# Sixty-four experts' gate and up products: four-pass float32 matmuls replaced by three products of rounded parts and remainders

## The chip, the cores and the metric

The kernel runs on one core of one Trainium2 chip. The metric is the device time of one execution in microseconds (us), from the program's start to its end; lower is better. Engines are named as in the profile: PE (matrix products), PEld (its weight loads), DVE (elementwise), ACT (activations and copies), POOL (here mostly indirect transfers), SP (issues transfers).

## The reference, cut to what matters

One layer of a hybrid encoder, 512 positions, width 1024, all in float32: an input projection into gMLP and mLSTM branches, two mixing projections, an output projection, a layer norm; then a mixture of experts, a gated embedding and a second layer norm. The change lies in the mixture alone:

```python
scores = sigmoid(xb @ w_router)                     # 128-position block, 64 experts
# keep 4 of 8 groups, then the top 8 experts of each position; weights scaled by 2.5
hg = einsum('td,edf->tef', xb, w_gate_e)            # w_gate_e: 64 x 1024 x 256
hu = einsum('td,edf->tef', xb, w_up_e)              # w_up_e:   64 x 1024 x 256
hid = silu(hg) * hu * combine[..., None]
routed = einsum('tef,efd->td', hid, w_down_e)       # w_down_e: 64 x 256 x 1024
out = routed + (silu(xb @ w_gate_s) * (xb @ w_up_s)) @ w_down_s
```

Each expert has 3 MB of float32 weights, so 192 MB pass through the core once. On average 64 of the 512 positions choose an expert (512 x 8 / 64); the kernel makes room for 128 and would run a second pass over all experts only if one of them were chosen more often. In this input it is not.

## The kernel before, in words

Every engine has one program, and they meet only in semaphores. Up to about 600 us the program computes the mixer, the first layer norm and the routing. Its big products are written as three single-pass products: ACT rounds a tile to the reduced type (float32r) with a copy, DVE subtracts to get the remainder (also float32r), and PE multiplies high by high, high by low and low by high (`product`, L1534 to L1539).

Then 64 experts go by in order (`experts_in_order`, L70: four written out, then a loop with four per turn; expert u uses slot j = u mod 4). Their products are plain float32. For expert u the engines do this, in the order of their programs:

- SP (`weights_of_pass`, L488): four gate/up buffers `gu` of 16 KB per partition and four down buffers `dn` of 8 KB. It waits for `gu_done` of expert u, issues the gate and the up load of expert u+4 (L463), waits for `dn_done` of expert u, and issues the down load of u+4 (L467). Gate and up are interleaved in the buffer, [k][gate 256, up 256], so each runs in pieces of 1 KB. The wait for `dn_done` comes while PE is already in the next expert, so the gate/up loads leave SP right behind the down load before them.
- PE (`expert`, L1835): 8 matmuls of 128x512 with `xgT` as the stationary tile (L1840, 16 records of two passes each), four small ones that make the token list of expert u+2 (L1795), 8 transposes of the gathered rows of expert u+1 (L1803), the down products of expert u-1 (`down`, L1831, 8 records), and 2 transposes of `hid` (L1852).
- ACT: silu of the gate half (L945), half of the copy of the transposed rows (L931), half of the copy of the down result (L941), the copy of `hidT` (L950).
- DVE: the one-hot of expert u+2 (L1352), `hid` = up x silu x weight (L1422), the list of u+2 (`list_of`, L1355 to L1368), the other half of the transposed rows (L1377), the other half of the down result (L1415), the row numbers for the scatter (L1372).
- POOL: gathers the rows of expert u+2 from memory (L653) as soon as its list is ready and `xg` is free, then scatters the result rows of expert u-1 (L666). These go through a transfer queue of their own, on the same 16 DMA engines as SP's loads.

In front of the loop DVE reads out a gate product (L1384), ACT takes its sigmoid (L924), POOL multiplies (L640) and DVE adds the result to the residual (`add_embedding`, L1390); PE starts expert 0 meanwhile. After the loop come the shared expert and the second layer norm.

## Time and profile before

| | |
|---|---|
| median of 3 runs | 1474.83 us (1471.09 to 1476.88) |
| the profiled execution | 1472.95 us, its span 1471.2 us |
| PE busy | 1388.1 us, 94% |
| DVE, ACT, POOL busy | 542.1 (37%), 345.5 (23%), 191.9 us (13%) |
| moved by DMA | 319.15 MB, mean 217 GB/s |
| granted TensorE clock, mean | 0.974 |

The span is the time between the first and the last instruction; the execution's own time is 1.75 us longer. The experts fill the stretch from about 611 to 1360 us, half of the span; in the page's 40 slices that is the part in which PE's digit is 9, DVE's is 2, ACT's is 1 and DMA's is 9. A share of busy time says how full an engine is, not that it sets the pace: for that one asks what its instructions waited for. PE's records overlap, since matmuls are pipelined, so the distance between two starts is what one matmul costs, not its own duration.

### The profile page before, as it was taken

How to read it: one execution, taken by the hardware profiler on the slowest of the kernel's cores; microseconds unless marked ns; L12 is line 12 of the kernel's file. 1: busy time of each engine (PE TensorE's matmuls, PEld its weight loads, DVE VectorE, ACT ScalarE, POOL GpSimd, SP SyncE). 2: the span in 40 equal slices, each digit the busy share in tenths (PEclk: the TensorE clock that was granted, in tenths of full speed). 3: DMA queues.
4: the chain of work that ended last, by engine and by line, in shares of the span. 5: the costliest groups of instructions: out<-in, count | busy, mean ns of one | idle time of the engine just before them, and what ended most of it. 6: DMA issues, size and time to landing. Idle time of an engine off the chain costs nothing.

```text
span 1471.2 us, 15806 instructions
## 1 busy us (share of the span) xinstructions
PE 1388.1 (94%) x5357; PEld 894.9 (61%) x5357; DVE 542.1 (37%) x1219; ACT 345.5 (23%) x526; POOL 191.9 (13%) x196
## 2 busy tenths in 40 slices
PE   6999999999999899899999999999999999999771
PEld 5887787777888788644544444544444544444661
DVE  4333444243344465622222222222222222222398
ACT  4312433422343223111111111111111111111311
POOL 2000003000000014211111111111111111111100
PEclk9999999999999999999999999999999999999886
DMA  6232120312334244699999999999998999992861
GB/s 230 86 103 69 57 86 29 114 58 86 114 100 165 86 143 146 218 350 338 327 318 307 311 308 321 309 325 315 311 310 292 313 321 317 324 324 94 327 265 57
DMA packets 197094, 319.15 MB, mean 217 GB/s; under 512 B 16232, under 2 KB 150976, under 8 KB 188480
## 3 DMA queue, kind: packets, MB, share of 16 engines
q1 hardware_dynamic: 172416, 273.69, 54.7%
q0 software_dynamic: 18784, 33.63, 6.3%
q10 hardware_dynamic: 5856, 11.34, 2.2%
q8 instruction: 22, 0.36, 0.1%
q14 instruction: 16, 0.13, 0.0%
HBM read 314.40 MB, written 38.80 MB: 240 GB/s over the span
## 4 chain that ended last, share of the span: by engine, by line
PE 88%; DVE 8%; issue 2%; ACT 1%; DMA 0%; POOL 0%; DVEq 0%; ACTq 0%; POOLq 0%
PE ps L1840 30%; PE aux L1831 15%; PE ps L1537 11%; PE ps L1538 11%; PE ps L1539 11%; PE ps L1803 4%; DVE yt L1463 2%; PE ps L1723 1%; PE aux L1852 1%; DVE state L1099 1%; PE aux L1617 1%; PE aux L1684 0%; PE aux L1619 0%; PE aux L1618 0%; DMA xg<-x_rows,ixg 0%
## 5 line engine op out<-in xcount | busy, mean ns | idle before, releaser
L1840 PE MATMUL ps<-gu,xgT 128*128 128x512 f32 x1024 | 451.9, 594 | 1.6 <-ACT xgT L931 1.6
L1840 PEld LDWEIGHTS ps<-gu,xgT 128*128 128x128 f32 x1024 | 190.7, 191 | 217.3 <-issue 215.4
L1831 PE MATMUL aux<-dn,hidT 128*128 128x512 f32 x512 | 230.4, 593 | 0.8 <-ACT hidT L950 0.8
L1422 DVE SCALAR_TENSOR_TENSOR hid<-ps,cw,sg 128x256 f32<-128x256 f32 x64 | 31.0, 484 | 396.6 <-PE ps L1840 396.6
L997 DVE TENSOR_TENSOR w_l<-raw,w_h 128x2048 fp32r<-128x2048 f32 x41 | 94.0, 2292 | 194.1 <-ACT w_h L703 194.1
L1831 PEld LDWEIGHTS aux<-dn,hidT 128*128 128x128 f32 x512 | 92.4, 191 | 92.8 <-issue 91.8
L703 ACT ACTIVATE w_h<-raw 128x2048 fp32r<-128x2048 f32 x48 | 91.7, 1915 | 190.0 <-PE ps L1539 174.7
L653 POOL DMA_INDIRECT xg<-x_rows,ixg x66 | 67.5, 1023 | 469.8 <-issue 350.1
L945 ACT ACTIVATE sg<-ps 128x256 f32<-128x256 f32 x64 | 24.6, 385 | 398.7 <-PE ps L1840 398.7
L1537 PE MATMUL ps<-xT_h,w_h 128*128 128x512 f32 x256 | 100.8, 394 | 1.0 <-DVE w_l L997 1.0
L1538 PE MATMUL ps<-xT_l,w_h 128*128 128x512 f32 x256 | 100.0, 391 | 0.0
L1539 PE MATMUL ps<-xT_h,w_l 128*128 128x512 f32 x256 | 99.9, 390 | 0.0
L1415 DVE COPY y_sb<-aux 128x512 f32<-128x512 f32 x64 | 44.3, 692 | 149.5 <-PE aux L1831 149.5
L666 POOL DMA_INDIRECT y_rows<-y_sb,ixs x64 | 64.7, 1011 | 168.6 <-DVE y_sb L1415 168.3
L941 ACT ACTIVATE y_sb<-aux 128x512 f32<-128x512 f32 x64 | 38.2, 597 | 185.1 <-PE aux L1831 185.1
L1537 PE MATMUL ps<-w_h,xT_h 128*128 128x512 f32 x192 | 75.7, 394 | 0.0
L1538 PE MATMUL ps<-w_l,xT_h 128*128 128x512 f32 x192 | 75.4, 393 | 0.0
L1539 PE MATMUL ps<-w_h,xT_l 128*128 128x512 f32 x192 | 75.2, 392 | 0.0
L1803 PE MATMUL ps<-ident,xg 128*128 128x128 f32 x520 | 73.9, 285 | 1.1 <-DVE sgp L1384 0.8
L1803 PEld LDWEIGHTS ps<-ident,xg 128*128 128x128 f32 x520 | 62.8, 193 | 1.6 <-DVE sgp L1384 1.2
L1537 PEld LDWEIGHTS ps<-xT_h,w_h 128*128 128x128 f32 x256 | 48.3, 189 | 11.2 <-DVE w_l L997 1.4
L1539 PEld LDWEIGHTS ps<-xT_h,w_l 128*128 128x128 f32 x256 | 48.3, 189 | 10.2
(310 smaller groups left out, 1715.4 us busy)
## 6 DMA issues: line engine op xcount, KB each, us to landing
gu<-in_w_gate_e SPq DMA_DIRECT2D x64, 1024.0 KB, 9.9
gu<-in_w_up_e SPq DMA_DIRECT2D x64, 1024.0 KB, 12.3
dn<-in_w_down_e SPq DMA_DIRECT2D x64, 1024.0 KB, 7.2
raw<-in_w_in SPq DMA_DIRECT2D x28, 1024.0 KB, 5.0
yt<-y_rows SPq DMA_DIRECT2D x3, 4096.0 KB, 16.0
raw<-in_w_pa SPq DMA_DIRECT2D x4, 1024.0 KB, 5.1
raw<-in_w_pb SPq DMA_DIRECT2D x4, 1024.0 KB, 5.0
raw<-in_w_out SPq DMA_DIRECT2D x4, 1024.0 KB, 5.0
```

What stands on the lines that cost most here:

```text
L653: pool.indirect_dma_start(xg[n][:, :], None, x1_rows, bass.IndirectOffsetOnAxis(ixg[q][:, 0:1], 0), bounds_check=last_token, oob_is_err=Fa ...
L666: pool.indirect_dma_start(y_rows, bass.IndirectOffsetOnAxis(ixs[j][:, 0:1], 0), y_sb[j % 2][:, :], None, bounds_check=last_row, oob_is_err ...
L703: nc.scalar.activation(w_h[s][:, :, :], raw[s][:, :, :], ACT.Copy).then_inc(hi_ready, 1)
L941: nc.scalar.activation(y_sb[n][:, 0:W], aux[:, 2, :], ACT.Copy).then_inc(y_act, 1)
L997: TT(w_l[s][:, :, :], raw[s][:, :, :], w_h[s][:, :, :].bitcast(F32), ALU.subtract).then_inc(lo_ready, 1)
L1415: nc.vector.tensor_copy(y_sb[n][:, W:2 * W], aux[:, 3, :]).then_inc(y_dve, 1)
L1537: mm(bank, a_h, b_h, start=first, stop=False)
L1538: mm(bank, a_h, b_l, start=False, stop=False)
L1539: return mm(bank, a_l, b_h, start=False, stop=last)
L1803: ins = nc.tensor.transpose(ps[:, k // HK, (k % HK) * P:(k % HK + 1) * P], xg[n][:, k:D:NK], ident[:, :])
L1831: ins = mm(aux[:, 2 + c, :], hidT[:, k, :], dn[j][:, k, c * W:(c + 1) * W], start=(k == 0), stop=(k == 1))
L1840: ins = mm(ps[:, 2, :], xgT[j % 2][:, k, :], gu[j][:, k, :], start=(k == 0), stop=(k == NK - 1))
```

## The change

- The gate/up product of each expert is made by `product`: 8 chunks of three float32r matmuls, 24 in all, where 8 float32 matmuls were. Gate and up lie in separate halves of the buffer, [gate or up][k][256], and each load is one contiguous 8 KB run per partition on both sides.
- ACT rounds the weights of expert u+1 (`high`, two halves of 128x2048) ahead of the silu of expert u; DVE subtracts (`low`, two halves of 128x2048, written over the float32 weights) ahead of `hid` of expert u. There are two `gu_h` buffers, and three `gu` and `dn` buffers in place of four.
- The transposed rows are rounded by ACT in one piece of 128x1024 (`xgt_hi`) and their remainder is taken by DVE (`xgt_lo`), after the list of expert u+2. There is one pair `xgT_h`, `xgT_l` where there were two `xgT`.
- ACT alone copies the down result out (128x1024); DVE no longer does.
- Lists and row numbers have six slots, and the loop has six experts per turn (three in front, the last behind it).
- Ahead of expert 0, DVE adds the embedding before it takes the first remainders, and ACT waits for the end of the gate product before it rounds.

```diff
+        at_gu = (at_r4, at_raw, at_split[1])
+        gu = [sb(f"gu{b}", [P, 2, NK, DE], F32, at) for b, at in enumerate(at_gu)]
+        gu_l = [sb(f"gu_l{b}", [P, 2, NK, DE], F32R, at) for b, at in enumerate(at_gu)]
+        gu_h = [sb(f"gu_h{m}", [P, 2, NK, DE], F32R, at) for m, at in enumerate((at_split[0], at_r5))]
+        xgT_h = sb("xgT_h", [P, NK, P], F32R, 24 * KB)
+        xgT_l = sb("xgT_l", [P, NK, P], F32R, 28 * KB)
...
+                    sp.dma_start(gu[b][:, n, :, :].rearrange("p k f -> p (k f)"),
+                                 A[w][bass.ds(e, 1)].rearrange("o (p k) f -> p (o k f)", k=NK)).then_inc(gu_landed[b], 16)
...
+                def next_load(e, s):
+                    wait_in_loop(gu_done, ps_no * NEXP + e - 2)
+                    gu_load(e, s % 3)
+                    wait_in_loop(dn_done, ps_no * NEXP + e - 2)
+                    dn_load(e, s % 3)
...
+                def high(e, s, i):
+                    act.wait_ge(gu_landed[s % 3], ps_no * (32 * turns(s % 3, 3)) + 32 * (among(s, i, 3) + 1))
+                    if s >= 2:
+                        act.wait_ge(gu_done, E0 + e - 1)
+                    for n in range(2):
+                        at = slice(n * HK, (n + 1) * HK)
+                        nc.scalar.activation(gu_h[s % 2][:, :, at, :], gu[s % 3][:, :, at, :], ACT.Copy).then_inc(gu_high, 1)
+
+                def rows_out(v, s, i):
                     act.wait_ge(dn_done, E0 + v + 1)
...
+                    nc.scalar.activation(y_sb[s % 2][:, :], aux[:, 2:4, :].rearrange("p c n -> p (c n)"),
+                                         ACT.Copy).then_inc(y_ready_x, 1)
+
+                def expert(u, s, i):
+                    if s == 0 and first:
+                        act.wait_ge(wp_added, NT)
+                    if s < NEXP - 1:
+                        high(u + 1, s + 1, i)
                     act.wait_ge(gu_done, E0 + u + 1)
                     nc.scalar.activation(sg[:, :], ps[:, 2, 0:DE], ACT.Silu).then_inc(silu_ready, 1)
-                    xgt_copy((j + 1) % 2, T0 + u + 2)
-                    if j or not isinstance(u, int):
-                        rows_out(u - 1, (j - 1) % 2, 32 * r + 16 * ((j - 1) // 2))
+                    xgt_hi(T0 + u + 2)
+                    if s:
+                        rows_out(u - 1, s - 1, i)
...
+            def xgt_lo(count):
+                dve.wait_ge(xgt_high, count)
+                TT(xgT_l[:, :, :], ps[:, 0:2, :].rearrange("p b (k s) -> p (b k) s", k=HK), xgT_h[:, :, :].bitcast(F32),
+                   ALU.subtract).then_inc(xgt_low, 1)
...
+                def low(e, s):
+                    for n in range(2):
+                        dve.wait_ge(gu_high, 2 * (E0 + e) + n + 1)
+                        at = slice(n * HK, (n + 1) * HK)
+                        TT(gu_l[s % 3][:, :, at, :], gu[s % 3][:, :, at, :], gu_h[s % 2][:, :, at, :].bitcast(F32),
+                           ALU.subtract).then_inc(gu_low, 1)
...
+                def expert(u, s, i):
+                    onehot_of(s % 2, u + 2, L0 + u + 1)
+                    if s < NEXP - 1:
+                        low(u + 1, s + 1)
                     dve.wait_ge(gu_done, E0 + u + 1)
                     dve.wait_ge(silu_ready, E0 + u + 1)
                     dve.wait_ge(list_ready, L0 + u + 1)
+                    STT(hid[:, :], ps[:, 2, DE:2 * DE], cw[s % 6][:, :], sg[:, :], ALU.mult, ALU.mult).then_inc(hid_ready, 1)
+                    list_of((s + 2) % 6, L0 + u + 3)
+                    xgt_lo(T0 + u + 2)
...
                 def expert(u, s, i):
-                    pe.wait_ge(xgt_act, T0 + u + 1)
-                    pe.wait_ge(xgt_dve, T0 + u + 1)
-                    pe.wait_ge(gu_landed[j], 32 * (W0 + r + 1))
-                    for k in range(NK):
-                        ins = mm(ps[:, 2, :], xgT[j % 2][:, k, :], gu[j][:, k, :], start=(k == 0), stop=(k == NK - 1))
+                    pe.wait_ge(xgt_high, T0 + u + 1)
+                    pe.wait_ge(xgt_low, T0 + u + 1)
+                    both = ps[:, 2, :].rearrange("p (a f) -> p a f", a=2)
+                    for n in range(2):
+                        pe.wait_ge(gu_low, 2 * (E0 + u) + n + 1)
+                        for k in range(n * HK, (n + 1) * HK):
+                            ins = product(both, ((xgT_h[:, k, :], xgT_l[:, k, :]),
+                                                 (gu_h[s % 2][:, :, k, :], gu_l[s % 3][:, :, k, :])), k, 0, k == 0, k == NK - 1)
                     ins.then_inc(gu_done, 1)
```

## Rows read from the trace of the kernel before

**Rows 1.** The page's part 1: busy us, share of span, instructions per engine.

```profile
PE 1388.1 (94%) x5357; PEld 894.9 (61%) x5357; DVE 542.1 (37%) x1219; ACT 345.5 (23%) x526; POOL 191.9 (13%) x196
```

**Rows 2.** Windows: stretch, its us, busy by engine, granted clock, DMA share, GB/s.

```profile
1100.00:1200.00 100.00, 100.00 (x332) 49.95 (x331) 25.07 (x94) 15.57 (x34) 17.22 (x17) 1.00 0.92 308
1380.00:1388.00 8.00, 8.00 (x37) 6.60 (x37) 3.58 (x3) 4.06 (x4) 0.00 (x0) 1.00 1.00 413
```

**Rows 3.** Waits, 700 to 1300 us: engine and line, releaser, total us, times, longest.

```profile
DVE hid L1422 <- PE ps L1840: 322.7, 52, 6.2
ACT sg L945 <- PE ps L1840: 315.3, 51, 6.2
```

**Rows 4.** Chain of waits, experts near the end: start us, us, what.

```profile
1331.46 6.87 PE ps L1840 x16
...
1339.41 3.44 PE aux L1831 x8
```

**Rows 5.** Timeline of one expert: start us, us, engine line op, idle before.

```profile
954.78 0.39 ACT L945 ACTIVATE sg<-ps 128x256 f32<-128x256 f32 x1 [6.14 <-PE ps L1840]
955.26 0.48 DVE L1422 SCALAR_TENSOR_TENSOR hid<-ps,cw,sg 128x256 f32<-128x256 f32 x1 [6.13 <-PE ps L1840]
...
956.32 0.68 DVE L1377 COPY xgT<-ps 128x512 f32<-128x512 f32 x1
...
957.15 1.02 POOL L653 DMA_INDIRECT xg<-x_rows,ixg  x1 [6.85 <-issue]
...
959.29 0.60 ACT L941 ACTIVATE y_sb<-aux 128x512 f32<-128x512 f32 x1 [2.84 <-PE aux L1831]
...
959.31 7.03 PE L1840 MATMUL ps<-gu,xgT 128*128 128x512 f32 x16
...
959.78 0.38 ACT L950 ACTIVATE hidT<-aux 128x256 f32<-128x256 f32 x1
...
960.73 0.67 SPq L463 DMA_DIRECT2D gu<-in_w_up_e  x1
```

**Rows 6.** Timeline of the input projection's reduced-precision products, 200 to 204 us.

```profile
199.88 0.39 PE L1537 MATMUL ps<-xT_h,w_h 128*128 128x512 f32 x1
...
200.56 0.39 PE L1537 MATMUL ps<-xT_h,w_h 128*128 128x512 f32 x1
```

**Rows 7.** Timeline after the last expert: two roundings, two remainders, DVE's last step.

```profile
1342.91 7.03 PE L1840 MATMUL ps<-gu,xgT 128*128 128x512 f32 x16
...
1363.06 0.06 DVE L1445 MEMSET mark<- 128x1 f32 x1 [3.13 <-issue]
1363.15 3.71 ACT L703 ACTIVATE w_h<-raw 128x2048 fp32r<-128x2048 f32 x2 [2.43 <-DVE mark L1445]
1365.09 4.49 DVE L1451 TENSOR_TENSOR w_l<-raw,w_h 128x2048 fp32r<-128x2048 f32 x2 [1.98 <-ACT w_h L703]
```

**Rows 8.** The page part 6: up loads, count, KB each, median us from issue to landing.

```profile
gu<-in_w_up_e SPq DMA_DIRECT2D x64, 1024.0 KB, 12.3
```

**Rows 9.** The gathers' line, L653: instructions, and their time to landing.

```profile
L653 POOL DMA_INDIRECT xg<-x_rows,ixg x66: 997/1016/1416, 604.6 to 1352.3; - x66
...
DMA to landing us min/median/max: 2.1/5.5/7.8
```

**Rows 10.** The scatters' line, L666: time to landing.

```profile
DMA to landing us min/median/max: 3.2/7.8/9.9
```

**Rows 11.** Timeline of the first experts, 606 to 640 us.

```profile
608.48 4.94 POOL L640 TENSOR_TENSOR sgp<-sgp,emb 128x512 f32<-128x512 f32 x4
...
609.48 0.63 ACT L924 ACTIVATE sgp<-sgp 128x512 f32<-128x512 f32 x1 [0.27 <-DVE sgp L1384]
...
611.30 4.48 DVE L1390 SCALAR_TENSOR_TENSOR xres<-xres,sgp 128x512 f32<-128x512 f32 x4
...
611.48 8.80 PE L1840 MATMUL ps<-gu,xgT 128*128 128x512 f32 x16 [0.83 <-ACT xgT L931]
...
634.33 6.17 PE L1840 MATMUL ps<-gu,xgT 128*128 128x512 f32 x14
```

More of the change, by code:

```diff
@@ L67, in wait_any, with experts_in_order, among, turns @@
         eng.wait_ge(s, value)
-def experts_in_order(eng, expert, n):
-    for u in range(4):
+def experts_in_order(eng, expert):
+    for u in range(3):
         expert(u, u, 0)
-    with eng.Fori(1, n // 4) as i:
-        for j in range(4):
-            expert(4 * i + j, j, i)
+    with eng.Fori(0, (NEXP - 4) // 6) as i:
+        for s in range(3, 9):
+            expert(6 * i + s, s, i)
+    expert(NEXP - 1, NEXP - 1, 0)
+def among(s, i, m):
+    return s // m + (6 // m) * i
+def turns(b, m):
+    return len(range(b, NEXP, m))
 def build(nc, A, out):
@@ L226, in build @@
         hidT = small2("hidT", [P, 2, P])
-        ixg = [small2(f"ixg{n}", [P, 1], U32) for n in range(4)]
-        ixs = [small2(f"ixs{n}", [P, 1], U32) for n in range(4)]
-        cw = [small2(f"cw{n}", [P, 1]) for n in range(4)]
+        ixg = [small2(f"ixg{n}", [P, 1], U32) for n in range(6)]
+        ixs = [small2(f"ixs{n}", [P, 1], U32) for n in range(6)]
+        cw = [small2(f"cw{n}", [P, 1]) for n in range(6)]
         list_parts = small2("list_parts", [P, NLIST])
@@ L237, in build @@
         off2 = small2("off2", [P, NT])
+        dn = [sb(f"dn{b}", [P, 2, D], F32, at) for b, at in enumerate((0, 8 * KB, spot2[0]))]
+        spot2[0] += 8 * KB
         assert ARENA + spot2[0] <= nc.sbuf_usable_end, (ARENA + spot2[0], nc.sbuf_usable_end)
@@ L373, in build @@
         load_ready = sem("load_ready")
-        gu_landed = [sem(f"gu_landed{j}") for j in range(4)]
-        dn_landed = [sem(f"dn_landed{j}") for j in range(4)]
+        gu_landed = [sem(f"gu_landed{b}") for b in range(3)]
+        dn_landed = [sem(f"dn_landed{b}") for b in range(3)]
+        gu_high = sem("gu_high")
+        gu_low = sem("gu_low")
         onehot_ready = sem("onehot_ready")
@@ L935, in experts_of_pass @@
+            def experts_of_pass(ps_no, first=False):
                 T0, E0, S0 = ps_no * (NEXP + 1), ps_no * NEXP, ps_no * (16 * NEXP // 2)
-                def rows_out(v, n, scattered_before):
-                    act.wait_ge(dn_done, E0 + v + 1)
-                    wait_any(act, scattered[n], S0 + scattered_before)
-                    nc.scalar.activation(y_sb[n][:, 0:W], aux[:, 2, :], ACT.Copy).then_inc(y_act, 1)
-                def expert(u, j, r):
+                def high(e, s, i):
[6 more added lines that the diff above has]
+                def rows_out(v, s, i):
+                    act.wait_ge(dn_done, E0 + v + 1)
+                    wait_any(act, scattered[s % 2], S0 + 16 * among(s, i, 2))
+                    nc.scalar.activation(y_sb[s % 2][:, :], aux[:, 2:4, :].rearrange("p c n -> p (c n)"),
[5 more added lines that the diff above has]
+                        high(u + 1, s + 1, i)
@@ L951, in expert @@
                                          ACT.Copy).then_inc(hidt_ready, 1)
-                xgt_copy(0, T0 + 1)
-                experts_in_order(act, expert, NEXP)
-                rows_out(NEXP - 1, 1, 16 * (NEXP // 2 - 1))
-            experts_of_pass(0)
+                if first:
+                    act.wait_ge(slice_done, S + 16)
+                high(0, 0, 0)
+                xgt_hi(T0 + 1)
+                experts_in_order(act, expert)
+                rows_out(NEXP - 1, NEXP - 1, 0)
+            experts_of_pass(0, first=True)
             act.wait_ge(load_ready, 1)
@@ L1841, in expert @@
                     ins.then_inc(gu_done, 1)
                     pe.wait_ge(list_ready, L0 + u + 2)
-                    list_of(j, u + 2, L0 + u + 3)
-                    transposes((j + 1) % 2, R0 + 32 * r + 16 * ((j + 1) // 2) + 16)
-                    if j:
-                        down(u - 1, j - 1, r)
-                    elif not isinstance(u, int):
-                        down(u - 1, 3, r - 1)
+                    list_of(s % 2, u + 2, L0 + u + 3)
+                    transposes((s + 1) % 2, R0 + 16 * (among(s + 1, i, 2) + 1))
@@ L1849, in expert @@
+                    if s:
+                        down(u - 1, s - 1, i)
                     pe.wait_ge(hid_ready, E0 + u + 1)
```

117 lines of the change are left out of this document (42 added, 75 removed).

## The prediction

> **What bounds the kernel now.** I read the page's busy shares first: PE 94%, DVE 37%, ACT 23% [rows 1]. Then a window inside the expert stretch: PE is busy for 100 of 100 us at the full granted clock, DVE 25, ACT 16, while the DMA engines are at 0.92 of their time and move 308 GB/s [rows 2]. So there are two candidates, and the waits separate them. DVE's `hid` and ACT's silu each sit idle some 6.2 us per expert until the gate/up product is done (322.7 us in 52 waits), and no wait of PE for a load is among them [rows 3]. PE's own stream sets the pace. Expert 2's gate/up starts at 634.33 [rows 11], expert 63's at 1342.91 [rows 7]: 61 periods, (1342.91 - 634.33) / 61 = 11.62 us each. In a period the 16 records of gate/up take 6.87 us and the down product 3.44 [rows 4]; the rest, 1.3 us, is list, transposes and the step to the next expert.
>
> **The product.** Where the same kernel uses three single-pass products, three of them start within 200.56 - 199.88 = 0.68 us, 0.227 each [rows 6]. Twenty-four cost 5.44 us in place of 6.87: 1.42 less per expert. PE's stream alone would then need 11.62 - 1.42 = 10.19 us (**PE floor**). The moving operand is now two runs of 256; no row shows that shape at this type, so I take no penalty; a price per matmul of 0.01 us would be 0.24 us per expert.
>
> **What is added beside it.** Rounding: two pieces of 128x2048 took 3.71 us on ACT, 1.86 each. Remainders: two pieces took 4.49 on DVE, 2.25 each [rows 7]. The rows' rounding on ACT and the down copy are 128x1024 from PSUM; 128x512 takes 0.60 and 128x256 0.39 [rows 5], so by the slope 1.0, by doubling 1.2; I take 1.05. The rows' remainder on DVE: 128x512 takes 0.68 [rows 5], so at most 1.36, and I take 1.25. Per expert ACT then does 3.71 + 1.05 + 1.05 + 0.39 + 0.38 = 6.6 us, DVE, whose share was 25 of 100 us or 2.9 us, about 2.9 - 0.69 (down half) - 0.68 + 1.25 + 4.49 = 7.3. Neither engine is full in 10.2 us. What counts is the order in which they can do it, so I follow three chains. Time 0 is the moment at which an expert's gate/up is seen done (954.78, silu starts); then `hid` starts at 0.48, the row copy on DVE at 1.54, the gather is issued at 2.37, the down product is seen done at 4.51, the next gate/up starts at 4.53, the up load is issued at 5.95 [rows 5]. Next gate/up start to its being seen done is 11.62 - 4.53 = 7.09, with the change 5.66.
>
> **Split chain.** Down product seen (4.51), ACT copies it (1.05), copies `hidT` (0.38): 5.94. It rounds the next expert's first half: 7.80. DVE takes both remainders, 2 x 2.25: 12.30. Only then comes `hid` of the expert whose product was done at about 10.2; that lateness of 2 us stays hidden, as PE wants `hid` behind the down product. But list and rows' remainder come behind `hid`: 1.06 + 1.25 gives 14.61, and the next gate/up can start, when PE wants it at 10.19 + 4.53 = 14.72. The chain is then 14.61 + 5.66 = 20.3 us for two experts, 10.1 each. It ties with PE.
>
> **Load chain.** With three buffers the up load of an expert leaves at 5.95 after the product three experts before, and ACT must have it before it rounds. Four buffers hid that. After landing: first rounding 1.86, remainders 4.49, list 1.06, rows' remainder 1.25, product 5.66 = 14.3. Three periods are 5.95 + landing + 14.3. With the landing of before, 12.3 us [rows 8], that is 32.55 / 3 = 10.85. But the loads change shape: 8 KB runs in place of 1 KB. At 0.92 of the DMA time they moved 308 GB/s, 335 at full; when the long contiguous rows of `yt` are loaded (L540), 413 at 1.00 [rows 2]. If all of the landing shrank by 335/413 it would be 10.0 us and the period 10.1; if half of it did, 11.1 and (5.95 + 11.1 + 14.3) / 3 = 10.45. I take the middle, as the gathers and scatters keep their shape. Throughput is no bound: 0.92 x 11.62 = 10.7 us of DMA time per expert at the old rate, 8.7 at the new one.
>
> The Trainium skill, "DMA: Bandwidth & Descriptors", section "Why small descriptors are slow", has a fixed overhead of about 3 cycles beside one cycle per 32 bytes. As an estimate from that page 1 KB costs 35 cycles for 32 and 8 KB 259 for 256, a factor of 0.925: the landing would be 11.4 and the period 10.55, about 6 us on the total. The rates of rows 2 ask for a larger gain than this rule gives; I leave the sum at the rows.
>
> **Gather chain.** The list stands behind the late `hid`, so the gather of two experts ahead is issued later: 12.30 + (957.15 - 955.26 = 1.89) = 14.19 after the reference product [rows 5], which is 4.0 after its own expert's product, not 2.37. Its rows must be there right after the next product, at 10.19 + 0.1: 6.3 us later. The gathers landed in 2.1 / 5.5 / 7.8 us (least, median, most) [rows 9]. If it is late, PE stands before the transposes, the down product moves, and through ACT's rounding the loop closes over two experts: 2 periods = (12.30 - 4.51) + 1.89 + landing + 4.5 = 14.2 + landing. At 5.5 this is 9.8 each (hidden), at 7.8 it is 11.0. Six list slots and the list ahead of the rows' remainder give back 1.25 us of this; behind the remainder it would be 10.5 at the median.
>
> **Period.** Three chains lie at 10.1 to 10.5 and one at 9.8 with a spread; I take **10.45**.
>
> **Ahead of the loop.** Before, expert 0's product started at 611.48, with DVE's additions (611.30 to 615.78) beside it [rows 11]. Now they come first. They wait for POOL, which ends at 613.42, so they end near 614.5; remainders 4.49 to 619.0, rows' remainder 1.25: product 0 starts at 620.3. ACT is no later: sigmoid until 610.11, rounding until 613.8, rows 614.8. PE has then stood for 9.7 us, and the product runs partly at 1.2 GHz, as before, when it took 8.80 in place of 6.87; I give it 7.3. Its end is seen at 627.8; rows' rounding 629.95, remainder 631.2, product 1 until 636.9, and product 2 starts at 636.9 + 4.53 = 641.4 against 634.33: **+7.1 us**, between 5 and 11. What hid the first copies before is gone here, since nothing else is left for PE.
>
> **Behind it.** The last product is 1.42 shorter. DVE no longer copies the last down result, so its closing step, at 1363.06 before, no longer holds up ACT's rounding at 1363.15 [rows 7]; ACT's copy is 0.45 longer. I take 1.5 us of gain, between 0 and 2. The tail behind is the same code.
>
> **Sum.** Against the profiled execution, 1472.95 us (span 1471.2 and 1.75 around it): 1472.95 + 7.1 - 61 x (11.62 - 10.45) - 1.4 - 1.5 = 1472.95 - 67.2, about 1406. That execution is 1.9 us under the median of the three runs; against the median it is 1407.6. I say **1407**.
>
> **The rivals.**
>
> 1. *PE stays the bound, all else hidden*: the loads land in 10 us and the gathers in time. For it: DVE and ACT have 3 us to spare per expert. Against: both other chains touch 10.1 with no slack, and landings scatter. Period 10.19: 1472.95 + 7.1 - 87.2 - 2.9 = 1390.
>
> 2. *The longer runs bring nothing*: landing 12.3, period 10.85, 1472.95 + 7.1 - 47.0 - 2.9 = 1430. For it: a load's landing is mostly time behind the load before it, as all three leave SP together. Against: the rates of rows 2.
>
> 3. *The gathers come too late, and the kernel is slower.* A gather's rows share the 16 engines with SP's loads, whose pieces get eight times as long; each row of 4 KB may wait behind one. The scatters, the same kind of transfer, took 7.8 in the median and 9.9 at most [rows 10]. At 7.8 the period is 11.0 and the time 1439; at 9.9 it is 12.05 and the time 1472.95 + 7.1 + 26.2 - 2.9 = 1503. It decides from a landing of 14.2 + x = 2 x 11.55, x = 8.9 us. For it: the list is later by 1.6 us and the slack of 6.3 lies below the old maximum of 7.8. Against: at the median it has 0.8 us left, and loads that finish sooner leave gaps. The Trainium skill's "DMA: Bandwidth & Descriptors", section "Queues, rings and completion order", says that each engine alternates between the queues one packet at a time; by that rule longer packets on SP's queue do delay the gathers. No row of before can show how much.
>
> 4. *No net change*: a mixture at a period of 11.4 to 11.7, for instance remainders on DVE slowed by POOL; I find no single row for it.
>
> **Chances.** The forecast (1396 to 1420) 0.50; rival 1 0.17; rival 2 0.15; rival 3 0.13, of which 0.04 stay faster; rival 4 0.05. Above 0.5% (7.4 us, about what a measurement of this kernel can tell from no change) faster: 0.50 + 0.17 + 0.15 + 0.04 = 0.86; within it 0.05; slower 0.09. The range reaches from rival 1 less 2 us of start and tail, 1388, to the gather at its old maximum with 3 us of start, 1442; it leaves out the slow end of rival 3 and some of rival 4.
>
> **What the changed profile would show.** The distance between gate/up starts: 10.2 (rival 1), 10.4 to 10.6, 10.85, or 11 and more. Twenty-four product starts 0.227 apart, or the split moving operand costs something. What ends PE's idle time: `xgt_lo` after ACT's rounding waiting for a load (load chain), a gather at the transposes (rival 3), `xgt_lo` alone (split chain). The landing of the up load, 10 to 11.4 or 12.3; of the gathers, 5.5 or above 6.3. Expert 2's product at 641. The prediction is wrong if the period falls outside 10.2 to 10.7, or if the granted clock, 1.00 in the expert stretch [rows 2], falls to the lower level once PE has gaps there.

## The result, and the profile after

Thirteen runs of the changed kernel have a median of 1485.44 us (1474.44 to 1488.25); thirteen of the kernel before, on the same chips, 1474.3 (1467.24 to 1476.98). The ratio estimated from these runs is 1.0064, with a 95% interval of 1.0041 to 1.0087 (the quotient of the two medians is 1.0076): slower, by 0.4 to 0.9%, a small change, but clear of zero. Forecast were 1407 us in a range of 1388 to 1442, and 0.86 for faster: the prediction was wrong in the direction and in the range. The profiled execution of the changed kernel took 1476.65 us (span 1474.9), 9 us under the median of its runs. One execution of the experiment early, its profiled one, was disturbed (1463.9 us, its other three 1433.1 to 1444.2): it is left out of the median, and its profile is not used.

The page of the changed kernel: part 1 (busy us, share, instructions), the head of part 4 (the chain that ended last, by engine and by line), and the up load in part 6.

```profile
PE 1325.0 (90%) x5869; PEld 996.4 (68%) x5869; DVE 818.7 (56%) x1283; ACT 633.3 (43%) x654; POOL 191.2 (13%) x196
...
PE 22%; DMA 19%; issue 10%; DVE 5%; ACT 1%; SPq 0%; ACTq 0%; DVEq 0%; POOLq 0%
...
gu<-in_w_up_e SPq DMA_DIRECT2D x64, 1024.0 KB, 11.6
```

Against [rows 1] PE lost 63 us of work while the span grew by 4, so PE now stands idle for what the products saved. The chain names DMA at 19%. The windows show where (stretch, its us, busy by engine with PE, PEld, DVE, ACT and POOL in this order, granted clock, DMA share, GB/s):

```profile
629.00:640.00 11.00, 9.05 (x45) 7.17 (x42) 7.45 (x12) 5.53 (x6) 1.02 (x1) 0.84 0.59 225
...
660.00:1260.00 600.00, 551.66 (x2389) 381.98 (x2388) 380.35 (x624) 329.56 (x313) 105.15 (x104) 0.97 0.83 317
744.00:748.00 4.00, 0.58 (x9) 0.48 (x7) 3.83 (x9) 0.46 (x2) 0.00 (x0) 1.00 0.90 349
748.00:752.00 4.00, 4.00 (x12) 2.13 (x11) 1.88 (x3) 1.02 (x1) 1.01 (x1) 0.57 0.47 188
752.00:760.00 8.00, 8.00 (x39) 5.91 (x38) 2.99 (x2) 5.29 (x5) 1.01 (x1) 1.00 0.65 220
```

In the expert stretch PE was busy for 100 of 100 us before [rows 2]; now it is idle for 48 of 600, and the clock is granted at 0.97. The waits of 700 to 1300 us name what it stands for (engine, operand and line, what it waited for, us in all, times, longest):

```profile
DVE gu_l L1443 <- ACT gu_h L961: 194.8, 52, 5.7
...
PE ps L1840 <- DMA xg<-x_rows,ixg: 45.8, 26, 3.6
ACT gu_h L961 <- DMA gu<-in_w_up_e: 28.0, 24, 2.4
...
PE ps L1574 <- DVE xgT_l L1411: 3.5, 5, 1.5
```

The waits of `hid` and the silu for the product, 6.2 us each in [rows 3], are gone but for some 0.7 us at the silu; what PE waits for is the gather of the next expert's rows, ahead of the transposes, in half of the experts. The timeline of one expert with a late gather and of one without (start us, us, engine, line, operation, idle before it and what ended it) answers [rows 5]:

```profile
737.67 1.02 POOL L670 DMA_INDIRECT xg<-x_rows,ixg  x1 [7.48 <-DVE cw L1402]
...
744.08 0.38 ACT L976 ACTIVATE sg<-ps 128x256 f32<-128x256 f32 x1
746.76 0.48 DVE L1461 SCALAR_TENSOR_TENSOR hid<-ps,cw,sg 128x256 f32<-128x256 f32 x1
...
747.56 1.40 PE L1840 MATMUL ps<-ident,xg 128*128 128x128 f32 x8 [3.42 <-DMA xg<-x_rows,ixg]
...
748.64 1.01 POOL L670 DMA_INDIRECT xg<-x_rows,ixg  x1 [8.10 <-issue]
...
748.75 5.08 PE L1867 MATMUL aux<-dn,hidT 128*128 128x512 f32 x8
...
951.15 1.14 PE L1840 MATMUL ps<-ident,xg 128*128 128x128 f32 x8
951.23 0.39 ACT L976 ACTIVATE sg<-ps 128x256 f32<-128x256 f32 x1 [0.70 <-PE ps L1576]
...
952.12 3.60 PE L1867 MATMUL aux<-dn,hidT 128*128 128x512 f32 x8
...
953.17 0.47 DVE L1461 SCALAR_TENSOR_TENSOR hid<-ps,cw,sg 128x256 f32<-128x256 f32 x1
...
954.22 1.22 DVE L1411 TENSOR_TENSOR xgT_l<-ps,xgT_h 128x1024 fp32r<-128x1024 f32 x1
...
955.05 1.01 POOL L670 DMA_INDIRECT xg<-x_rows,ixg  x1 [6.60 <-issue]
...
955.71 0.48 PE L1574 MATMUL ps<-gu_h,xgT_h 128*128 128x512 f32 x1
...
956.86 0.39 SPq L481 DMA_DIRECT2D gu<-in_w_up_e  x1
```

The first line is the late gather itself: PE waited for it until 747.56, 9.9 us after its issue. In the first expert, `hid` starts 2.68 us after the silu and the next gather 4.56; in the second 1.94 and 3.82. Over the 61 periods the means are 2.23 and 4.16; before they were 0.48 and 2.37 [rows 5]. After the wait of 3.42 us the clock falls to a mean of 0.57 in 748 to 752, so mostly the 1.2 GHz level: the transposes take 1.40 in place of 1.14 and the down product 5.08 in place of 3.60. The gathers' line and the scatters' last line, against [rows 9, 10]:

```profile
who waited for it (us, times):
  PEld ps L1840: 56.5, 32
  PE ps L1840: 53.5, 31
...
DMA to landing us min/median/max: 2.1/6.4/10.0
```

```profile
DMA to landing us min/median/max: 3.2/9.3/12.1
```

I measured the period as the distance between silu starts. Its mean over 61 is 11.58 us, where 11.62 stood before and 10.45 was forecast. The least, met where nothing is late, is 10.22, and 13 of the 61 lie below 10.3. The start (timeline, 609 to 645 us) answers [rows 11]:

```profile
609.82 5.93 DVE L1425 SCALAR_TENSOR_TENSOR xres<-xres,sgp 128x512 f32<-128x512 f32 x4 [0.41 <-POOL sgp L657]
...
615.67 4.48 DVE L1443 TENSOR_TENSOR gu_l<-gu,gu_h 128x2048 fp32r<-128x2048 f32 x2
...
620.08 1.21 DVE L1411 TENSOR_TENSOR xgT_l<-ps,xgT_h 128x1024 fp32r<-128x1024 f32 x1
...
621.39 0.77 PE L1574 MATMUL ps<-gu_h,xgT_h 128*128 128x512 f32 x1 [10.77 <-DVE xgT_l L1411]
...
632.51 0.76 PE L1574 MATMUL ps<-gu_h,xgT_h 128*128 128x512 f32 x1 [1.95 <-issue]
...
644.23 0.48 PE L1574 MATMUL ps<-gu_h,xgT_h 128*128 128x512 f32 x1
```

By the silus of expert 2 and 63 the span splits in three: the start is 8.6 us later (forecast 7.1 - 1.4 = 5.7), the 61 periods are 2.0 shorter (forecast 71.4), what follows is 2.9 shorter (forecast 1.5). Together +3.7 us, the difference of the two spans.

### The profile page after: what moved, and what is told of

The parts are those of the page before. It is cut to its first block, busy times and chain, and to the rows that moved or that the text cites. A ratio compares the mean times of both kernels' runs of the same rounds, so it can differ in the third digit from the quotient of the medians.

```text
span 1474.9 us, 17143 instructions
## 1 busy us (share of the span) xinstructions
PE 1325.0 (90%) x5869; PEld 996.4 (68%) x5869; DVE 818.7 (56%) x1283; ACT 633.3 (43%) x654; POOL 191.2 (13%) x196
## 4 chain that ended last, share of the span: by engine, by line
PE 22%; DMA 19%; issue 10%; DVE 5%; ACT 1%; SPq 0%; ACTq 0%; DVEq 0%; POOLq 0%
DMA xg<-x_rows,ixg 13%; PE aux L1867 9%; DMA gu<-in_w_up_e 6%; PE ps L1574 3%; PE ps L1575 3%; PE ps L1576 3%; PE ps L1840 3%; DVE yt L1500 2%; DVE stat L1527 0%; PE aux L1889 0%; DVE xres L1524 0%; DVE w_l L1488 0%; DVE xres L1547 0%; ACT gu_h L961 0%; ACT w_h L720 0%
## 5 line engine op out<-in xcount | busy, mean ns | idle before, releaser
L1443 DVE TENSOR_TENSOR gu_l<-gu,gu_h 128x2048 fp32r<-128x2048 f32 x128 | 287.5, 2288 | 233.1 <-ACT gu_h L961 233.1
L961 ACT ACTIVATE gu_h<-gu 128x2048 fp32r<-128x2048 f32 x128 | 238.0, 1910 | 39.5 <-DMA gu<-in_w_up_e 38.0
L1574 PE MATMUL ps<-gu_h,xgT_h 128*128 128x512 f32 x512 | 206.9, 404 | 17.6 <-DVE xgT_l L1411 15.6
L1576 PE MATMUL ps<-gu_h,xgT_l 128*128 128x512 f32 x512 | 201.1, 393 | 0.0
L1575 PE MATMUL ps<-gu_l,xgT_h 128*128 128x512 f32 x512 | 201.0, 393 | 0.0
L1840 PE MATMUL ps<-ident,xg 128*128 128x128 f32 x520 | 78.6, 297 | 54.4 <-DMA xg<-x_rows,ixg 53.5
L1574 PEld LDWEIGHTS ps<-gu_h,xgT_h 128*128 128x128 f32 x512 | 97.6, 191 | 37.9 <-issue 19.2
L1576 PEld LDWEIGHTS ps<-gu_h,xgT_l 128*128 128x128 f32 x512 | 96.9, 189 | 20.9
L1575 PEld LDWEIGHTS ps<-gu_l,xgT_h 128*128 128x128 f32 x512 | 97.2, 190 | 18.6
L948 ACT ACTIVATE xgT_h<-ps 128x1024 fp32r<-128x1024 f32 x65 | 66.5, 1024 | 95.4 <-PE ps L1840 95.4
L1411 DVE TENSOR_TENSOR xgT_l<-ps,xgT_h 128x1024 fp32r<-128x1024 f32 x65 | 79.2, 1219 | 18.8 <-ACT xgT_h L948 18.6
## 6 DMA issues: line engine op xcount, KB each, us to landing
gu<-in_w_up_e SPq DMA_DIRECT2D x64, 1024.0 KB, 11.6
```

The lines of the kernel that those rows point to most:

```text
L948: nc.scalar.activation(xgT_h[:, :, :], ps[:, 0:2, :].rearrange("p b (k s) -> p (b k) s", k=HK), ACT.Copy).then_inc(xgt_high, 1)
L961: nc.scalar.activation(gu_h[s % 2][:, :, at, :], gu[s % 3][:, :, at, :], ACT.Copy).then_inc(gu_high, 1)
L1411: TT(xgT_l[:, :, :], ps[:, 0:2, :].rearrange("p b (k s) -> p (b k) s", k=HK), xgT_h[:, :, :].bitcast(F32), ALU.subtract).then_inc(xgt_low, 1)
L1443: TT(gu_l[s % 3][:, :, at, :], gu[s % 3][:, :, at, :], gu_h[s % 2][:, :, at, :].bitcast(F32), ALU.subtract).then_inc(gu_low, 1)
L1574: mm(bank, a_h, b_h, start=first, stop=False)
L1575: mm(bank, a_h, b_l, start=False, stop=False)
```

## The experiments

My theory after the result (A in the expectations) was that the gathers come late (issued 1.8 us later, landing later), and that each late one costs by itself; behind that I suspected the load chain (C). The rivals: the remainders on DVE (the split chain) set the period whatever the transfers do; or the 8 KB pieces of the loads (B) are the whole loss. The names join what was changed: "after" is the change as made, "es" is early_start, "sp" the earlier gate/up load, "short" 1 KB pieces, "deep" gathers three experts ahead. Each row has the median, the ratio to the kernel before as run beside it with its interval, the mean period, and for 660 to 1260 us the waits of PE for gathers and those of ACT for up loads (us in all, times), and the DMA share:

| kernel | us | ratio | period | PE for gathers | ACT for up loads | DMA |
|---|---|---|---|---|---|---|
| before | 1474 | 1 | 11.62 | 0 | - | 0.93 |
| blong | 1477.5 | 1.0029 [1.0008, 1.0050] | 11.69 | 0 | - | 0.85 |
| as changed | 1485.4 | 1.0064 [1.0041, 1.0087] | 11.58 | 45.5, 26 | 31.6, 26 | 0.83 |
| short | 1471.7 | 0.9994 [0.9962, 1.0026] | 11.41 | 35.7, 31 | 62.0, 48 | 0.93 |
| early | 1438.7 | 0.9763 [0.9711, 0.9815] | - | - | - | - |
| early_start | 1438.5 | 0.9780 [0.9728, 0.9832] | 10.88 | 29.9, 22 | 79.8, 51 | 0.89 |
| after_sp | 1489.9 | 1.0104 [1.0055, 1.0153] | 11.65 | 48.2, 30 | 0 | 0.85 |
| es_sp | 1439.7 | 0.9773 [0.9732, 0.9814] | 10.97 | 33.4, 32 | 0 | 0.89 |
| es_short | 1444.6 | 0.9779 [0.9747, 0.9811] | 11.05 | 25.8, 20 | 106.8, 52 | 0.95 |
| es_sp_short | 1416.5 | 0.9615 [0.9586, 0.9644] | 10.65 | 17.1, 33 | 37.0, 46 | 0.99 |
| after_deep | 1450.4 | 0.9829 [0.9801, 0.9856] | 11.11 | 0 | 86.8, 50 | 0.87 |
| es_deep | 1404.4 | 0.9507 [0.9480, 0.9534] | 10.49 | 0 | 124.0, 55 | 0.91 |
| after_sp_deep | 1398.6 | 0.9473 [0.9440, 0.9505] | 10.24 | 0 | 0 | 0.95 |
| es_sp_deep | 1392.1 | 0.9446 [0.9416, 0.9477] | 10.24 | 0 | 46.6, 31 | 0.94 |
| es_sp_short_deep | 1423.4 | 0.9643 [0.9624, 0.9662] | 10.79 | 0 | 139.6, 49 | 0.98 |

**The list ahead of the second remainder (early).** DVE takes one remainder, `hid`, list and rows' remainder, and then the other remainder.

```diff
                 def expert(u, s, i):
...
                     if s < NEXP - 1:
-                        low(u + 1, s + 1)
+                        low(u + 1, s + 1, range(0, 1))
...
                     xgt_lo(T0 + u + 2)
+                    if s < NEXP - 1:
+                        low(u + 1, s + 1, range(1, 2))
```

> The changed kernel with one thing moved: DVE takes only the first half of the next expert's weight remainder ahead of `hid`, and the second half behind the rows' remainder. So `hid` and the list no longer wait for the second half, and the gather leaves about 2.4 us after the expert's product, not 3.7 to 4.6. Theory A (late gathers): PE stands 53.5 us for gathers only because they are issued too late for the tail of their landing times (up to 10 us against a slack of some 6). With the slack back at 7.9 us these waits fall under 10 us, the lowered clock goes with them, the period falls from 11.58 to 10.2 to 10.4 us and the time to 1395 to 1410 us. Rival B (long load pieces): the gathers land later because the loads' pieces are 8 KB; landings stay at 6.4 median and 10 at most, waits of 15 to 30 us remain, 1415 to 1445 us. Rival C (three buffers): the up load is late for ACT's rounding and paces the loop; that is not touched, the period stays at 11 or more, 1440 to 1480 us.

It took 1438.7 us, 47 less than the change as made, by an order on DVE alone. So the order in which DVE works is on the path, and with it goes more than half of the 78 us between forecast and result. It is not the 1395 to 1410 that the theory of late gathers alone asked for. The edit brings both the gather's issue and the rows' remainder forward, so it does not tell the two chains apart.

**And the embedding behind the first remainders (early_start).**

```diff
                 if not again:
                     gate_read(0)
-                    dve.wait_ge(x1_stored, 16 * NT)
-                    add_embedding(0)
                 low(0, 0)
                 xgt_lo(T0 + 1)
+                if not again:
+                    dve.wait_ge(x1_stored, 16 * NT)
+                    add_embedding(0)
```

> The kernel of the run early, and beside it DVE takes expert 0's remainders ahead of the additions of the embedding, which PE does not need. The first product should start near 617 to 618 us in place of 621.4, so 3 to 4 us less than the run early if the start is on the path; no difference if the second expert waits for the additions in another way (ACT may round expert 1's weights only behind them).

1438.5 us, the same as early: the medians can't tell this part of the start. The profiles show some 4 us: from the issue of the first gather to expert 2's silu it takes 41.2 us here (605.69 to 646.84) and 45.5 in the change as made (604.51 to 649.98), and es_sp_deep against after_sp_deep, below, shows the same, 41.3 against 45.6; the order of the remainders is in this too. In its profile the first remainders took 5.85 us for two beside POOL's work, not 4.48, and the rows' remainder ended at 620.1, 1.2 us sooner than in the change as made, though the first gather had been issued 1.2 us later. Its period is 10.88, `hid` follows the silu by 0.53 and the gather by 2.45. The waits of PE and ACT in 660 to 1260 us:

```profile
ACT gu_h L961 <- DMA gu<-in_w_up_e: 79.8, 51, 3.2
...
PE ps L1843 <- DMA xg<-x_rows,ixg: 29.9, 22, 5.1
```

Gathers issued 1.7 us sooner are still late 22 times, and now ACT waits for the up load in nearly every expert, at a landing of 12.3 us. Both chains are there.

**1 KB pieces in the change (short), 8 KB pieces in the kernel before (blong).** The loads of short keep the old layout in SBUF, `[k][gate, up]`; blong loads as the change does and reads two runs of 256 in the old four-pass product.

```diff
-                    sp.dma_start(gu[b][:, n, :, :].rearrange("p k f -> p (k f)"),
-                                 A[w][bass.ds(e, 1)].rearrange("o (p k) f -> p (o k f)", k=NK)).then_inc(gu_landed[b], 16)
+                    sp.dma_start(gu[b][:, :, n * DE:(n + 1) * DE],
+                                 A[w][bass.ds(e, 1)].rearrange("o (p k) f -> p (o k) f", k=NK)).then_inc(gu_landed[b], 16)
```

> The changed kernel with the old layout of the gate/up buffer, so that each load again runs in pieces of 1 KB; order of work as changed. Rival B (long pieces delay the gathers): gathers land as before, 5.5 us median and about 7.8 at most, PE's waits for them fall from 53.5 to under 25 us, and the time falls to 1430 to 1460 us. Theory A (issue too late, landing times much the same): the gathers' landing moves by under 0.5 us, the waits stay at 40 us or more, and with loads that land 0.5 to 1 us later (12.3 for the up load in place of 11.6) the time is 1475 to 1500 us.

> The kernel before, with nothing changed but the layout of the gate/up buffer, so that its loads run in pieces of 8 KB. PE's stream bounds it, so the time should stay within 0.5% of 1474 us in any theory; what it is for is the landing. Rival B: the gathers' landing rises from 5.5 / 7.8 (median, most) to 6.4 / 10 as in the changed kernel. Theory A: it stays within 0.5 us, as the difference comes from the changed kernel's other timing. The share of DMA time should fall from 0.92 by a tenth or so.

blong is the plain measurement of the disputed cost: its product still takes four passes, so almost nothing waits (one gather in the whole execution, 2.9 us). Its period is 0.07 longer than before; what that is, the two runs in a four-pass product perhaps, I did not isolate. Its gathers, its scatters, and its expert stretch:

```profile
DMA to landing us min/median/max: 2.1/5.2/9.4
```

```profile
DMA to landing us min/median/max: 3.2/9.8/11.0
```

```profile
660.00:1260.00 600.00, 600.00 (x1969) 299.39 (x1968) 157.51 (x572) 96.30 (x208) 105.07 (x104) 1.00 0.85 314
```

The longer pieces take the DMA share from 0.93 to 0.85 at the same 314 to 316 GB/s. They leave the landing of the up load where it was, 12.3 us, and put the slowest gather from 7.8 to 9.4 and the scatters' median from 7.8 to 9.8 [rows 8 to 10]. The gate load's median landing fell, from 9.9 to 9.2, and so did the gathers' median, from 5.5 to 5.2: the pieces lengthen the tail of the gathers and not their median. In the change, 1 KB pieces are 14 us better by the medians (1471.7 against 1485.4) and 0.7%, or 10 us, by the ratios, with the scatters back at 7.5 in the median and 8.9 at most, and the slowest gather at 9.1; but the gathers' median is 7.0, above the 6.4 of the change as made, and not the 5.5 that theory B expected. The pieces are a part of the loss and not the whole of it: short is no faster than the kernel before, where B asked for 1430 to 1460. The Trainium skill, "DMA: Bandwidth & Descriptors", section "Queues, rings and completion order", has each engine serve its queues in turn, one packet at a time; blong's scatters and slowest gathers agree with it, its median gather does not show it. The factor of 0.925 that its section "Why small descriptors are slow" gives is near the share measured, 0.85 / 0.93 = 0.914, but the landing of 11.4 worked out from it was not met: blong's is 12.3.

**Gate and up load issued at the product (after_sp, es_sp).** SP waited for the down product before it issued the next gate/up loads, whose buffer was free since the product. Now they go first. es_sp is early_start with this.

```diff
-                def next_load(e, s):
+                def next_gu(e, s):
                     wait_in_loop(gu_done, ps_no * NEXP + e - 2)
                     gu_load(e, s % 3)
+
+                def next_dn(e, s):
                     wait_in_loop(dn_done, ps_no * NEXP + e - 2)
                     dn_load(e, s % 3)
...
-                        next_load(6 * i + s, s)
+                        next_gu(6 * i + s, s)
+                        next_dn(6 * i + (s - 1), s - 1)
```

> The changed kernel with one thing moved: SP no longer puts the wait for the down product ahead of the next gate/up load, so the gate/up load of an expert leaves when its buffer is free, right after the product three experts before, 4.5 to 6 us sooner; the down load leaves when it did. Theory C (the loads pace ACT): the 38 us in which ACT waits for the up load go, and with them `hid` and the list come 0.5 us sooner on the mean; time 1455 to 1475 us. Theory A (the gathers alone): the order of ACT and DVE still puts the list behind the second remainder, PE still waits 40 us or more for gathers; time within 10 us of the changed kernel, 1475 to 1490. If 2 MB of load right ahead of each gather delay it further, it is slower still, above 1490.

> The run early_start plus the earlier gate/up load of the run after_sp. In early_start ACT waits 85 us for up loads and PE 34 us for gathers. Theory C: the 85 us go and the period falls from 10.9 to 10.4; 1400 to 1420 us. Theory A alone: the waits for loads were off the path, the period stays at 10.8 to 10.9 and the time at 1430 to 1445. If the gathers now stand behind 2 MB of load just issued, their median rises from 6.1 to over 7 and the time stays above 1440.

> The run early_start with the gate/up loads in pieces of 1 KB. Theory B (long pieces lengthen the tail of the gathers): the longest landing falls from 10.5 to about 9, PE's waits for gathers from 34 to under 15 us, the time by 10 to 25 us to 1415 to 1428. If only the lateness of the issue counts, 1435 to 1450, since the loads take a little longer.

> All three together: second remainder last, gate/up load at once, pieces of 1 KB. If each removes a part of its own (list lateness, load lateness, tail of the gathers), PE's floor of 10.23 us per expert is nearly reached: period 10.3, 1395 to 1405 us. If the three share one cause (the DMA engines are full at this pace), it is no faster than the better of es_sp and es_short.

After_sp's waits for up loads are gone, and it is no faster (1489.9 against 1485.4, intervals that overlap). Its one wait of PE in 660 to 1260 us, and its gathers:

```profile
PE ps L1844 <- DMA xg<-x_rows,ixg: 48.2, 30, 2.9
```

```profile
DMA to landing us min/median/max: 2.1/7.8/9.4
```

The loads now leave just ahead of the gather, whose median goes from 6.4 to 7.8. What the load chain gave, the gather chain took. The same with the better DVE order: es_sp (gathers 8.8 in the median) and es_short (1 KB pieces; 6.3, but ACT waits 106.8 us for loads) have ratios within 0.1% of early_start's (medians 1439.7 and 1444.6 against 1438.5). Only the two together, es_sp_short, bring something: 1416.5, period 10.65, short of the 1395 to 1405 expected if each took away a part of its own. So two chains lie side by side, and shortening one lengthens the other or uncovers it.

**Gathers three experts ahead (the four "deep" kernels).** A third row buffer, and the lists and gathers one expert earlier. A gather then has a whole period more to land in.

```diff
+        xg.append(sb("xg2", [P, D], F32, spot2[0]))
...
-                    wait_for((list_ready, ps_no * NU + u + 3), (xgt_done, ps_no * (NEXP + 1) + u + 1))
-                    gather(s % 2, (s + 2) % 6)
+                    wait_for((list_ready, ps_no * NU + u + 4), (xgt_done, ps_no * (NEXP + 1) + u + 1))
+                    gather(s % 3, (s + 3) % 6)
...
-                    onehot_of(s % 2, u + 2, L0 + u + 1)
+                    onehot_of((s + 1) % 2, u + 3, L0 + u + 2)
...
-                    list_of((s + 2) % 6, L0 + u + 3)
+                    list_of((s + 3) % 6, L0 + u + 4)
```

> The changed kernel with its order of work, its loads and its weights' path untouched, but with three row buffers in place of two: lists and gathers run three experts ahead, so that a gather has one period (10 us) more to land. Theory A (the late gathers are what ate the gain): PE's waits for gathers, 53.5 us, go to nothing, the lowered clock behind them goes too, and what is left is the split chain and the load chain: period 10.3 to 10.7, time 1400 to 1425 us. Rival C (three weight buffers): `hid` comes 2.2 us late on the mean in any case and ACT waits for up loads; the gathers only took up slack that the loads would take otherwise; period above 11.1, time above 1450 us.

> The run es_sp (8 KB pieces, load at once, second remainder last) with gathers three experts ahead. Its gathers landed in 8.8 us median against a slack of 7.8, and PE waited 35 us for them. Theory A: these go, period 10.23 to 10.35, 1385 to 1400 us: PE's floor. If the DMA engines themselves are the bound at this pace (share 0.89 in es_sp), it stays at 1410 or more.

> The run es_sp_short (1 KB pieces) with gathers three experts ahead. There the DMA share was 0.97, the period 10.65, PE's waits for gathers 19 us. If the gathers are all: 1390 to 1400 us, like es_sp_deep. If the 1 KB pieces fill the DMA engines (10.7 us of DMA time per expert, from the 0.92 of 11.62 before), the period stays at 10.5 to 10.7 and the time at 1408 to 1418, while es_sp_deep with 8 KB pieces is faster: then the long pieces, which cost time in the change as made, are worth having once the gathers have slack.

after_deep is the change as made with late gathers taken out of it. Its waits, and its chain of waits by line, both for 660 to 1260 us:

```profile
ACT gu_h L966 <- DMA gu<-in_w_up_e: 86.8, 50, 3.6
...
PE ps L1584 <- DVE xgT_l L1416: 31.2, 34, 1.5
```

```profile
by line: DMA gu<-in_w_up_e 29.0%; PE aux L1879 14.3%; issue 10.0%; PE ps L1584 9.9%; PE ps L1586 8.9%; PE ps L1585 8.9%; ACT gu_h L966 5.7%; PE ps L1850 4.2%; DVE xgT_l L1416 3.4%; DVE hid L1471 1.4%; ACT sg L981 1.0%; SPq L482 0.9%; SPq L4
```

No gather is waited for, though they land in 9.1 us in the median; the clock is 1.00 again; the time falls by 35 us to 1450.4. What is left ends at the remainder `xgt_lo`, and behind it stands the up load (12.7 us): this is the load chain. By the expectation above this is rival C's outcome (a period above 11.1, a time above 1450), at its very edge, and not theory A's 1400 to 1425: late gathers cost 35 us, and most of what then still lacks is the loads'. es_sp_deep takes that away too. Its expert stretch, and its chain by line:

```profile
660.00:1260.00 600.00, 600.00 (x2693) 420.69 (x2692) 431.24 (x700) 366.51 (x351) 120.62 (x118) 1.00 0.94 355
```

```profile
by line: PE aux L1885 33.6%; PE ps L1590 18.0%; PE ps L1592 17.9%; PE ps L1591 17.8%; PE ps L1856 9.6%; PE aux L1907 2.2%; PE aux L1848 0.9%
```

PE is busy for 600 of 600 us and the chain is PE alone: 1392.1 us (1389.42 to 1398.16), 5.5% under the kernel before, and the best of both kernels and all experiments. The 1 KB pieces now turn round: es_sp_short_deep needs 1423.4, somewhat above the 1408 to 1418 expected if the DMA engines are full, at a DMA share of 0.98 and 139.6 us of waits for up loads. Its DMA engines work 0.98 x 10.79 = 10.6 us per expert, those of es_sp_deep 0.94 x 10.24 = 9.6. Long pieces save 31 us here; where gathers have no slack they cost 14 (as changed against short), 23 (es_sp against es_sp_short) or nothing by the ratios (early_start against es_short).

**DVE's order and SP's order apart (after_sp_deep, es_deep).** With the gathers out of the way, one of them at a time: after_sp_deep keeps the change's order on DVE and issues the loads early; es_deep has the other order and late loads.

> The run after_deep (the change as made with gathers three experts ahead) and the gate/up load issued as soon as its buffer is free. after_deep had a period of 11.11 with ACT waiting 93 us for up loads and PE 33 us for the rows' remainder. If the load chain holds those 0.9 us above PE's floor (my formula, with a landing near 12), they go almost whole: period 10.2 to 10.4, 1393 to 1410 us. If it is the split chain, with its order of DVE (second remainder ahead of `hid`), that is too long by itself, the period stays at 10.6 or more: 1420 to 1440 us.

> The run es_sp_deep (1392 us) without the earlier gate/up load: second remainder last, start as in early_start, gathers three ahead, loads as in the change. If the loads pace the loop whatever DVE's order is, the period lies at 10.6 to 10.9 and the time at 1418 to 1435 us; if taking the second remainder last is enough to hide a late load, it is within 10 us of es_sp_deep, under 1402.

The expert stretch of after_sp_deep:

```profile
660.00:1260.00 600.00, 600.00 (x2699) 420.27 (x2699) 427.19 (x706) 370.12 (x352) 118.54 (x117) 1.00 0.95 357
```

and es_deep's waits, 660 to 1260 us:

```profile
ACT gu_h L966 <- DMA gu<-in_w_up_e: 124.0, 55, 4.5
...
PE ps L1586 <- DVE xgT_l L1416: 7.5, 9, 1.5
```

In after_sp_deep all 61 periods lie under 10.3 with both remainders ahead of `hid`, which starts 1.88 us behind the silu: the split chain by itself holds nothing up, and that rival falls. From 1450.4, the early loads alone give 52 us, the other order alone 46, both 58. The early loads alone already reach the PE floor; the 6 us between after_sp_deep and es_sp_deep lie in the start, as their periods are equal at 10.24. es_deep, at a period of 10.49, met neither expectation (10.6 and more, or under 1402 us): with the second remainder last, most of a late load is hidden, though ACT waits 124.0 us for loads.

## Why the prediction was wrong

**PE floor: right.** 10.19 was said; the clean periods are 10.22 to 10.24, with 24 products 0.227 apart. The split moving operand costs nothing to see. es_sp_deep at 1392.1 is at rival 1's 1390.

**Durations beside it: right.** The 128x1024 copies took 1.02 (1.05 said), the rows' remainder 1.22 (1.25), rounding 1.91 per piece (1.86), remainders 2.29 (2.25).

**Split chain: right.** Said to tie with PE at 10.1 and to be hidden; after_sp_deep shows 10.24.

**Gather chain: the step that failed, and with it the sign.** The prediction set the median landing, 5.5 us, against a slack of 6.3 and called it hidden, and gave a chance of 0.13 to the rest. Three things in it were wrong. First, a landing is a spread, and a late one isn't made good by an early one: PE waited in 31 of 65 gathers, 53.5 us in all, at a median of 6.4. Second, the landings of before were read at their length under the old loads; they grew to 6.4 in the median and 10.0 at most. blong shows most of the longer tail as due to the pieces (7.8 to 9.4 at most) and nothing of the median (5.2); what raised the median I did not isolate. Third, long waits have a tail of their own: after 9 of PE's 14 longest gaps for gathers (1.84 to 3.61 us) the clock fell to the lower level, and the down product takes 1.48 us more in the case shown. The issue was as forecast: without a wait of ACT for a load it comes 4.0 us behind the end of the product in the mean, 6.2 ahead of need. After such a wait it comes later (5.1 in the mean), yet the gather is late no more often, 13 times in 31 against 17 in 29 (60 experts from 660 us on). after_deep removes the late gathers: 35 us in the medians, (11.58 - 11.11) x 61 = 29 us in the profiles. The mechanism is rival 3's, at a smaller size: its formula for the mean asks for a landing of 8.9 to lose everything, and the median was 6.4. The formula lacked the spread. With the gathers out of the way the sign is as forecast (1450.4 us, ratio 0.9829), but the time still lies outside the range: that rest is the load chain's (after_sp_deep, 1398.6).

**Load chain: right as a mechanism, its landing mis-sized.** The prediction took 11.1, halfway between 12.3 and what the rate of `yt`'s loads would give. With the new loads it was 12.3 in blong and early_start and 12.7 in after_deep: the term was 1.2 to 1.6 us too small. At 12.7 the prediction's own formula gives (5.95 + 12.7 + 14.3) / 3 = 10.98 where after_deep has 11.11, and at 10.45 it has 40 us less: (11.11 - 10.45) x 61. The 0.13 that is left over stays unplaced. Rival 2, that the longer runs bring nothing, was nearly right for the landing of the up load: between kernels that differ in the pieces alone it went from 12.3 to 12.3 (before, blong), 12.3 to 11.6 (short, as changed) and 12.8 to 12.3 (es_short, early_start); with early loads it went from 15.9 to 9.2 and from 15.7 to 15.3 (es_sp_short, es_sp; es_sp_short_deep, es_sp_deep), at periods that differ. The 11.6 on the changed kernel's page does not last: with the late gathers gone (after_deep) it is 12.7. Throughput had been put at 8.7 us of DMA time per expert; it is 0.85 x 11.69 = 9.9 in blong, still no bound.

**Period: the combination failed too.** The largest of the chains' means was taken, but the period was 11.58 where the two chains alone asked for 10.98 (load) and (14.2 + 6.4) / 2 = 10.3 (gather, by the formula at the measured median). In 660 to 1260 us, 51.8 periods, the changed kernel spends 600 - 51.8 x 10.22 = 71 us above the PE floor. PE stands for gathers in 45.5 of them and for the rows' remainder in 2.7; the other 22 or so are an estimate by difference of what the lowered clock costs (0.97 in the mean). So in this profile the late loads hardly reach PE, and while PE stands for gathers the loads have time to land; take the late gathers away and the load chain shows (after_deep), take the late loads away and the gathers still hold the period at 11.65 (after_sp). Both signs of being wrong that the prediction named have come: the period outside 10.2 to 10.7, and the lower clock level behind gaps of PE.

**Ahead of the loop: direction right, size short.** Product 2 started at 644.23, 9.9 late in place of 7.1. The additions ended at 615.7 and not 614.5, so product 0 came at 621.39 and not 620.3. The rest is a lower clock that the prediction didn't have: it let PE wait before product 1 and gave that product full speed, but after PE stood for 1.95 us, with a clock of 0.84 over 629 to 640, it took 7.0 us (632.51 to 639.55) where 5.66 was taken. **Behind it** brought 2.9 in place of 1.5, its direction right.

Sum of the misses, on the profiled execution: start 2.9, periods 69.4, behind it -1.4: 70.9, the distance from 1405.8 to 1476.65. The 69.4 are 29 for gathers and 40 for loads if the gathers are mended first; in the other order the loads give nothing (after_sp), so neither part is a price by itself. Against the medians it is 78 us, since that execution lies 9 under its median.

## What to carry to other kernels

Where a transfer's slack is near its landing time, read the least, median and most of the landing, and count each one beyond the slack as a stall with its price (and the lower clock that may follow it); a median below the slack is no cover. A product made cheaper takes the slack from every transfer in the loop at once, so the depth of the buffers and the moment of issue are part of the change: here a third row buffer and loads issued one wait sooner turned +0.6% into -5.3% (after_sp_deep). When two chains share a queue, fixing one alone can show nothing (after_sp, es_sp), so judge them together.

## What had not been expected of the hardware

A 9% lower share of the DMA engines (0.93 to 0.85, blong) at the same rate left the up load's landing at 12.3, shortened the gate load's by 0.7 us (9.9 to 9.2), and made the slowest gathers and the median scatter 1.6 and 2.0 us longer. With three experts of lookahead and 355 GB/s in flight, a gather of some 1 us on POOL landed in 8.8 us in the median (es_sp_deep), against 5.5 in the kernel before. A gap of PE of 1.95 us in the start, and one of 3.42 us in the middle of the loop, were both followed by the lower clock level: 0.84 over 11 us and 0.57 over 4 us. Others were not: of the changed kernel's gaps for gathers of 1.8 us and more, nine were followed by a mean of 0.50 to 0.64 over 4 us and five, of 1.99 to 3.00 us, by 1.00. Beside POOL's work the four additions on DVE took 5.93 us with their waits for it, and 2.48 behind it (early_start); two remainders took 5.85 beside it and 4.48 alone.
